# Gate loads issued earlier, the last z block cut in two, z's banks exchanged and the gelu products moved, in a hybrid attention/recurrence/MoE layer

## Chip, cores and metric

One core of one Trainium2 chip runs the whole layer as one program. The metric is device time in microseconds (us) of an execution. All arithmetic is float32 (some of it in the fp32r form for the attention keys and queries).

## What is computed

The layer takes 512 latent tokens and 128 context tokens of width 1024 (640 tokens, five tiles of 128) and computes, once:

```python
sh1, sc1, g1, sh2, sc2, g2 = silu(cvec) @ w_mod + b_mod          # six rows of 1024, for latent and for context
h  = rms_norm(x, norm1) * (1 + sc1) + sh1
z  = h @ w_in                       # columns: q 512, k 128, v 128, xr 512, gb 512
q, k = rms_norm(q), rms_norm(k); latent tokens also get rotary positions
attn = softmax(q k^T / 8) v         # 8 heads of 64, 2 key heads; latent: own 512 keys + 128 cached; context: own 128
xc  = conv4(xr)                     # along the tokens, per channel
r, i = sigmoid(xc @ lru_wa + ba), sigmoid(xc @ lru_wx + bx)       # per direction, blocks of 64 x 64
h_t = a_t h_{t-1} + sqrt(1 - a_t^2) i_t xc_t,   a = exp(8 r log_sigmoid(lambda))      # both directions
rec = (forward + backward) * gelu(gb)
x = x + g1 * (concat(attn, rec) @ w_out)
x = x + g2 * moe(modulated rms_norm(x))     # top 1 of 4 groups, in it top 2 of 8 experts, SwiGLU, 256 wide
```

## The kernel before

Each engine has its own hand-written instruction stream (`pe`, `act`, `dve`, `pool`, `sp` for the DMA queue of SyncE), and semaphores join them. Nothing is planned at run time before the experts: the order in each stream is the order in the code. Engine and DMA issue are in order: an instruction of ScalarE that waits also holds back the DMAs written after it in the same stream.

**The front (0 to 63 us).** SyncE loads the token rows, then `w_mod` in blocks: eight half blocks for the first two modulation rows (semaphores `wm_in[0..3]`), a block of `w_in`, eight more half blocks (`wm_in[4]` and `wm_in[5]`), another block of `w_in`, and then whole blocks of 1 MB numbered from 8, each two issued when TensorE has finished with their places. TensorE forms the silu(c) products with them (`first_modulation`, L1399, in two halves), turns the normalised rows (`x_turn`, L1375), turns modulation rows into columns (`mod_turn`, L1408), and begins the projection of the recurrent columns (`z`, L1465): block m of 128 columns, part 0 the 512 latent tokens and part 1 the 128 context tokens, each over eight chunks of the contraction; blocks 0 and 1 are done in two runs of four chunks, `fore` and `aft`, since VectorE scales the second four chunks of hT later. After blocks 0 and 1 come `gates(0)` to `gates(7)` (L1440), matrix products of xc with `gate_w`, between the other z blocks and the later modulation blocks (`modulation(n)`, L1387).

ScalarE's stream in the front is: the load of the identity; wait for the c rows; tanh of them (L516, it becomes silu(c)); eight small parameter loads into `prow` (L519, L523, L524), all turned by one TensorE transpose at L1417; the squares of the token rows; the eviction of half of the turned rows (L541); **then a wait for `wm_in[5]`, the last first-round blocks of w_mod**; the eight loads of the gate weights (L556), of the rope tables (L558, L559), of two gains and of the cached values (L560 to L562); and then the evictions of z blocks 0 and 1 (`z_evict`, L576). VectorE's convolution `conv(0)` (L938, L940) waits for the eviction, and `gates(0)` on TensorE waits for `gate_in` (the eight gate loads), for `conv(0)` and, in its second half, for z block 1's eviction.

**The middle (63 to 204 us).** z blocks 2 to 5, the gates, the qkv projection (`qkv`, L1477) of tiles in the order 4, 0, 1, 2, 3 with `turn(i)` (L1488), the transposes of a tile's normalised q and k, two tiles behind; and at its end z blocks 6 and 7 around `turn(3)` and `turn(4)`. `JOBS` numbers these works j = 0 to 12 (z0 to z5, q0 to q4, z6, z7); work j writes its wide part to PSUM bank `1 + j % 2` and its narrow one to bank 3. `free(j, part)` waits for the eviction of the work that used that bank two works earlier.

**Attention (204 to 278 us).** 40 units n (head by head, tiles 0 to 4). TensorE writes the scores of unit n (L1587) to banks 0 and 1 for even n and 2 and 3 for odd n; VectorE takes the maximum (L1079), ScalarE the exponential (L668), VectorE divides (L1085), TensorE transposes unit n-3 (L1596), ScalarE copies (L663), and TensorE multiplies by v four units together (L1614). The scores of units 0 and 1 wait for the evictions of the z blocks that lie in their banks (`z_ev`), those of unit n > 1 for the exponential of unit n-2. VectorE multiplies the recurrent result by the gelu branch (L1092, `mix_rec`, four times) after units 4, 8, 12 and 16. SyncE waits for all four (L402 and before) before it loads what lies in the same SBUF: the broadcast modulation rows (L406 to L413, `mod2_in`, needed at unit 37), the router's weights and tables (L416 to L420, `route_in`, needed at unit 38), and the first two experts (6 MB).

**After it.** Output projection (L1549), routing, and then steps over pairs of experts whose weights (3 MB each) come through a ring of six places; a place is refilled when the step that used it is done (L329, L332, L479).

Of the kernel before, what the change touches and what calls it, by code (L numbers as in the profile page):

```python
# [7 lines left out]
ACT = mybir.ActivationFunctionType  # L8
# [8 lines left out]
P = 128  # L17
D = 1024
DC = D // P
LAT = 512  # L20
CTX = 128
# [5 lines left out]
HEADS, KV, HD = 8, 2, 64  # L27
QK = HEADS + KV
QKVW = (QK + KV) * HD
QW = HEADS * HD  # L30
# [46 lines left out]
def build(nc, a):  # L77

    with ExitStack() as ctx:
# [430 lines left out]
        def _(act):  # L510
            step = chain(act, "act")
            rows = lambda v: v.rearrange("(c p) -> c p", p=P)
            act.dma_start(ident[:, :], a["k_ident"]).then_inc(S["ident_in"], 16)

            act.wait_ge(S["par_c"], 1)
            act.activation(small[:, C_TH:C_TH + 16], par[:, 0:16], ACT.Tanh, scale=0.5).then_inc(S["csil"], 1)  # L516
            for v, r in ((a["norm1"][0], R_N1), (a["conv_b"][0], R_CB)):
                n = v.shape[0] // P
                act.dma_start(prow[r:r + n, :], rows(v)).then_inc(S["par_in"], 16)  # L519
            for v, r in ((a["conv_w"][0], R_CW), (a["lru_ba"][0], R_BA), (a["lru_bx"][0], R_BX),  # L520
                         (a["lru_lambda"][0], R_LAM), (a["state_lru"][0, 0], R_ST)):
                n = v.shape[0] * v.shape[1] // P
                act.dma_start(prow[r:r + n, :], v.rearrange("k (c p) -> (k c) p", p=P)).then_inc(S["par_in"], 16)  # L523
            act.dma_start(prow[R_BM:ROWS, :], a["b_mod"][0, 0:WIDE].rearrange("(r p) -> r p", p=P)).then_inc(S["par_in"], 16)  # L524

            for t in range(NT):
                act.wait_ge(rows_in[t], 16)
# [17 lines left out]
            def mod_out(g):  # L545

                act.wait_ge(S["mod_ev"], g + 2)
                for v in range(2):
                    act.dma_start(a["mod_rows"][v, g * WIDE:(g + 1) * WIDE].rearrange("(q n) -> q n", q=4),
                                  msb[v:v + 97:32, :]).then_inc(S["mod_out"], 16)  # L550
            act.wait_ge(wm_in[5], 64)
            act.wait_ge(S["cleared"], 4)
            for k, w in enumerate((a["lru_wa"][0], a["lru_wx"][0])):
                for d in range(2):
# [9 lines left out]
            def z_evict(m, parts=(0, 1)):  # L564

                j = JOB["z", m]
                for k in parts:
                    bank, n = ((1 + j % 2, LAT), (6 if m == 1 else 3, CTX))[k]
                    if m < LC:
                        dst = xr[:, m, (LAT0, CTX0)[k]:(LAT0, CTX0)[k] + n]  # L570
                    else:
                        dst = gb[:, m - LC, k * LAT:k * LAT + n]
                    if m > LC + 1 and k == 0:
                        act.wait_ge(S["mod_ev"], m - LC + 1)
                    act.wait_ge(S["z_mm"], 2 * j + k + 1)
                    act.activation(dst, ps[:, bank, 0:n], ACT.Copy if m < 6 else ACT.Gelu_apprx_tanh)\  # L576
                       .then_inc(S["z_ev"], 1)
            def gates(u):
# [30 lines left out]
            def squares(i):  # L609
                j = JOB["q", i]  # L610
                act.wait_ge(S["z_mm"], 2 * j + 2)
                if i:
                    act.wait_ge(S["qss"], i)
                act.activation(sqv[:, 0:QW], ps[:, 1 + j % 2, :], ACT.Square).then_inc(S["qsq"], 1)
                act.activation(sqv[:, QW:QK * HD], ps[:, 3, 0:KV * HD], ACT.Square).then_inc(S["qsq"], 1)

            def q_out(i):
# [31 lines left out]
            z_evict(6, (0,))  # L649
            q_out(3)  # L650
            z_evict(6, (1,))
            z_evict(7, (0,))
            q_out(4)
            z_evict(7, (1,))

            for n in range(N + 8):
                m = n - 3
# [184 lines left out]
        def _(dve):  # L842
# [147 lines left out]
            def heads(i):  # L990
# [4 lines left out]
                   .then_inc(S["qss"], 1)  # L995
                dve.wait_ge(S["qrs"], i + 1)
                q0, q1, q2 = (qwork[:, b, :].rearrange("p (h n) -> p h n", h=QK) for b in range(3))
                parts = ((0, HEADS, 1 + j % 2), (HEADS, KV, 3))
                for lo, n, bank in parts:
                    dve.tensor_tensor(q0[:, lo:lo + n, :], ps[:, bank, 0:n * HD].rearrange("p (h n) -> p h n", h=n),  # L1000
                                      qkst[:, 1, lo:lo + n].unsqueeze(2).broadcast_to([P, n, HD]), ALU.mult)\
# [74 lines left out]
            for n in range(N + 1):  # L1076
                if n < N:
                    dve.wait_ge(S["s_mm"], n + 1)
                    step(dve.tensor_reduce(sm[:, 0, n:n + 1], scores(n), AXY, ALU.max))  # L1079
                    dve.tensor_scalar(sm[:, 1, n:n + 1], sm[:, 0, n:n + 1], -SCALE, None, ALU.mult).then_inc(S["nbias"], 1)  # L1080
                if 1 <= n <= N:
                    dve.wait_ge(S["prob"], n)
                    k = KEYS if n - 1 < HEADS * LT else CTX
                    step(dve.reciprocal(sm[:, 3, n - 1:n], sm[:, 2, n - 1:n]))
                    dve.tensor_scalar(prob[:, (n - 1) % 3, 0:k], prob[:, (n - 1) % 3, 0:k], sm[:, 3, n - 1:n], None, ALU.mult)\  # L1085
                       .then_inc(S["prob_n"], 1)
                if n in (4, 8, 12, 16):
                    m = n // 4 - 1
                    dve.wait_ge(S["gelu"], 1)
                    dve.wait_ge(S["z_ev"], 4 * LC)  # L1090
                    dve.wait_ge(S["z_mm"], 2 * len(JOBS))
                    dve.tensor_tensor(HM[:, LC + m, :], gb[:, m, :], xc[:, m, :], ALU.mult).then_inc(S["mix_rec"], 1)  # L1092
                if n == N - 2:
                    dve.wait_ge(S["mod2_in"], 16 * 10)
                    dve.wait_ge(S["route_in"], 16 * 6)
                    step(dve.memset(ones, 1.0))
                    dve.wait_ge(S["mrow_t"], 3)
                    step(dve.tensor_copy(mcol2, ps[:, 5, 256:256 + 5 * DC]))
                    dve.scalar_tensor_tensor(out=scalec, in0=scalec, scalar=1.0,
                                             in1=mcol2[:, 4 * DC:5 * DC].unsqueeze(1).broadcast_to([P, 2, DC]),  # L1100
                                             op0=ALU.add, op1=ALU.mult).then_inc(S["prepared"], 1)
                    dve.wait_ge(S["prepared"], 1)
# [262 lines left out]
        def _(pe):  # L1365
# [58 lines left out]
            first_modulation(6, 0)  # L1424
            x_turn(4)
            mod_turn(0)

            def gates(u):
                m, d = u // 2, u % 2
# [23 lines left out]
            def z(m, part, chunks=range(DC)):  # L1453

                j = JOB["z", m]
                lo, n, bank = ((0, LAT, 1 + j % 2), (LAT, CTX, 6 if m == 1 else 3))[part]
                if chunks[0] == 0:
                    if m % 2 == 0:
                        pe.wait_ge(w1_in[m // 2], 16)
                    if m >= 2:  # L1460
                        free(j, part)
                for c in chunks:
                    if m == 0:
                        pe.wait_ge(S["hT"], 2 * c + 1 + part)
                    ins = pe.matmul(ps[:, bank, 0:n], w1v[:, c, m * P:(m + 1) * P], HM[:, c, lo:lo + n],  # L1465
                                    start=(c == 0), stop=(c == DC - 1))
                if chunks[-1] == DC - 1:
                    ins.then_inc(S["z_mm"], 1)

            def qkv(i, part):  # L1470
                j, t = JOB["q", i], TILE[i]
                if i == 0:
                    pe.wait_ge(S["wqkv_in"], 64)
                lo, n, bank = ((0, QW, 1 + j % 2), (QW, QKVW - QW, 3))[part]
                free(j, part)
                for c in range(DC):
                    ins = pe.matmul(ps[:, bank, 0:n], HM[:, c, t * P:(t + 1) * P], wqv[:, c, lo:lo + n],  # L1477
# [57 lines left out]
            for i in range(2, NT):  # L1535
                qkv(i, 0)
                turn(i - 2)
                qkv(i, 1)
            for m, i in ((6, 3), (7, 4)):
                z(m, 0)  # L1540
                turn(i)
                z(m, 1)


            def project(t, half, chunks=range(DC)):
# [12 lines left out]
            for n in range(N + 7):  # L1558
# [19 lines left out]
                if n < N:  # L1578
                    t, h = n // HEADS, n % HEADS
                    g, b = h // (HEADS // KV), 2 * (n % 2)  # L1580
                    if n < 2:
                        pe.wait_ge(S["z_ev"], 4 * LC - 1 + n)
                    else:
                        pe.wait_ge(S["prob"], n - 1)
                    for lo, k, bank in ((0, HALF, b), (HALF, HALF, b + 1)) if t < LT else ((KEYS, CTX, b),):
# [269 lines left out]
```

## Time and profile before

| | |
|---|---|
| median of 3 runs | 637.49 us (637.21 to 638.04) |
| profiled execution, its own time | 639.4 us |
| its span | 637.4 us |
| TensorE busy | 597.0 us (94%) |
| VectorE busy | 352.5 us |
| ScalarE busy | 177.2 us |
| DMA, mean | 276 GB/s, 176.23 MB |

The span is the time from the first to the last recorded instruction; the execution's own time holds 2.0 us around it. "Busy" adds the durations of an engine's instructions. `PEclk` in a row of a stretch is the TensorE clock that was granted, as a share of 2.4 GHz: 1.00 is 2.4 GHz and 0.50 is 1.2 GHz. One float32 matrix product is shown as two instructions. "DMA share" may pass 1 a little. In rows of waits, `A <- B` reads "A sat idle until B ended".

### The profile page before, as it was taken

Reading aid. Unit: us, or ns where it says so; the run is one execution under the profiler, and the core shown is the slowest. Engines: PE = TensorE matmul, PEld = TensorE weight load, DVE = VectorE, ACT = ScalarE, POOL = GpSimd, SP = SyncE. Lnnn points to the kernel's source line nnn. Section 1 sums busy time; section 2 is a strip of 40 time slices with the busy share of each in tenths; the row PEclk is TensorE's granted clock in tenths of the full one; section 3 lists DMA queues with packets and bytes.
Section 4 is the critical chain, followed back from the end, with each engine's and each line's share of the span. In section 5 each row is a group of like instructions: output and inputs, shape, how many; then the busy total and the mean of one; then the engine's idle time right before and its main releaser. Section 6 shows DMA issues by size and latency. Waiting matters only on the chain.

```text
span 637.4 us, 9456 instructions
## 1 busy us (share of the span) xinstructions
PE 597.0 (94%) x3309; PEld 332.6 (52%) x3310; DVE 352.5 (55%) x786; ACT 177.2 (28%) x369; POOL 94.6 (15%) x131
## 2 busy tenths in 40 slices
PE   3997999999999899999999989999999999689887
PEld 1543455456656677645555545555555555345443
DVE  1743799766564987764666883433334334312446
ACT  4201687811134777731111101100110110000000
POOL 4000011121243000000000111122122121201200
PEclk9898999999999999999999999999999999988999
DMA  8999543540009809719213959999999999999867
GB/s 307 375 362 357 215 140 138 214 174 1 1 20 265 319 23 244 320 54 414 93 67 121 385 174 386 419 419 417 420 419 414 418 420 418 421 420 418 331 251 287
DMA packets 48129, 176.23 MB, mean 276 GB/s; under 512 B 10972, under 2 KB 18152, under 8 KB 34400
## 3 DMA queue, kind: packets, MB, share of 16 engines
q1 hardware_dynamic: 36848, 154.86, 62.2%
q0 software_dynamic: 6688, 15.58, 7.0%
q10 hardware_dynamic: 4560, 5.35, 2.5%
q8 instruction: 21, 0.34, 0.2%
q14 instruction: 12, 0.10, 0.0%
HBM read 163.31 MB, written 21.14 MB: 289 GB/s over the span
## 4 chain that ended last, share of the span: by engine, by line
PE 71%; DMA 11%; SPq 7%; DVE 5%; ACTq 2%; issue 2%; ACT 1%; POOL 1%; POOLq 0%; DVEq 0%
PE ps L1732 16%; PE ps L1549 11%; PE ps L1465 8%; PE ps L1748 7%; PE ps L1477 5%; DMA expert_w<-exp_w_up 5%; PE ps L1587 4%; PE ps L1614 4%; PE ps L1440 3%; SPq L358 3%; PE ps L1596 3%; SPq L329 2%; PE ps L1700 2%; DMA w<-w_mod 2%; ACTq L556 2%; DMA gate_w<-lru_wx 2%
## 5 line engine op out<-in xcount | busy, mean ns | idle before, releaser
L1732 PE MATMUL ps<-expert_w,hT_mixT 128*64 128x256 f32 x1120 | 136.8, 394 | 11.1 <-DMA expert_w<-exp_w_up 10.9
L1732 PEld LDWEIGHTS ps<-expert_w,hT_mixT 128*64 128x64 f32 x1120 | 84.7, 137 | 67.4 <-issue 21.2
L1465 PE MATMUL ps<-hT_mixT,w 128*128 128x128 f32 (+1 forms) x256 | 74.3, 444 | 2.2 <-DVE hT_mixT L915 2.2
L1549 PE MATMUL ps<-w,hT_mixT 128*128 128x512 f32 x160 | 71.9, 597 | 0.0
L1748 PE MATMUL ps<-expert_w,w 128*64 128x512 f32 x280 | 65.8, 598 | 0.0
L738 ACT ACTIVATE w<-ps 128x128 f32<-128x128 f32 x36 | 10.0, 278 | 193.1 <-PE ps L1732 193.1
L1465 PEld LDWEIGHTS ps<-hT_mixT,w 128*128 128x128 f32 x256 | 39.5, 193 | 37.1 <-issue 33.9
L1301 DVE SCALAR_TENSOR_TENSOR w<-w,ps 128x128 f32<-128x128 f32 x36 | 10.3, 288 | 86.8 <-ACT w L738 86.8
L1319 DVE TENSOR_TENSOR w<-ps,w 128x1024 f32<-128x1024 f32 x18 | 22.0, 1225 | 59.9 <-PE ps L1748 59.9
L1477 PE MATMUL ps<-w_qkv,hT_mixT 128*128 128x512 f32 (+1 forms) x160 | 53.2, 488 | 0.2 <-DVE v_tok L1003 0.2
L1549 PEld LDWEIGHTS ps<-w,hT_mixT 128*128 128x128 f32 x160 | 29.1, 191 | 29.9 <-issue 29.7
L1477 PEld LDWEIGHTS ps<-w_qkv,hT_mixT 128*128 128x128 f32 x160 | 29.8, 190 | 22.1 <-issue 19.7
L1748 PEld LDWEIGHTS ps<-expert_w,w 128*64 128x64 f32 x280 | 19.0, 136 | 33.0 <-issue 30.8
L1079 DVE TENSOR_REDUCE softmax_stat<-ps 128x1 f32<-128x640 f32 (+1 forms) x40 | 28.6, 716 | 11.9 <-PE ps L1587 11.9
L1587 PE MATMUL ps<-k_stack,q_stack 128*128 128x320 f32 (+1 forms) x144 | 30.6, 331 | 3.2 <-ACT q_work L668 3.2
L831 POOL DMA_INDIRECT y_rows<-w,slot_row_now x17 | 23.9, 1409 | 55.2 <-DVE w L1319 53.0
L1587 PEld LDWEIGHTS ps<-k_stack,q_stack 128*128 128x128 f32 x144 | 21.3, 188 | 16.7 <-issue 11.5
L668 ACT ACTIVATE q_work<-ps,softmax_stat 128x640 f32<-128x640 f32 (+1 forms) x40 | 28.3, 708 | 4.3 <-DVE softmax_stat L1080 3.8
L663 ACT ACTIVATE w_qkv<-ps 128x640 f32<-128x640 f32 (+1 forms) x40 | 24.7, 618 | 14.5 <-PE ps L1596 14.2
L815 POOL DMA_INDIRECT w<-h_rows,slot_token_now x17 | 17.6, 1036 | 67.1 <-PE ps L1700 67.1
L1614 PE MATMUL ps<-w_qkv,v_tok 128*64 128x256 f32 x168 | 25.6, 400 | 0.0
L1596 PE MATMUL ps<-ident,q_work 128*128 128x128 f32 x168 | 25.2, 274 | 0.0
(285 smaller groups left out, 766.6 us busy)
## 6 DMA issues: line engine op xcount, KB each, us to landing
expert_w<-exp_w_down SPq DMA_DIRECT2D x31, 1024.0 KB, 19.4
expert_w<-exp_w_gate SPq DMA_DIRECT2D x29, 1024.0 KB, 15.0
expert_w<-exp_w_up SPq DMA_DIRECT2D x29, 1024.0 KB, 17.9
w_mod_ring<-w_mod SPq DMA_DIRECT2D x14, 1024.0 KB, 6.5
y_rows<-zero_rows POOLq DMA_DIRECT2D x10, 512.0 KB, 9.3
expert_w<-y_rows SPq DMA_DIRECT2D x10, 512.0 KB, 8.9
recurrence<-w_mod SPq DMA_DIRECT2D x8, 512.0 KB, 10.6
w<-w_in SPq DMA_DIRECT2D x4, 1024.0 KB, 14.6
```

The costliest lines, as they stand in the source:

```text
L663: act.activation(probT[:, m % HEADS, 0:k], wide[:, 4 * 512:4 * 512 + k], ACT.Copy).then_inc(S["pT_a"], 1)
L668: act.activation(probs(n), scores(n), ACT.Exp, scale=SCALE, bias=sm[:, 1, n:n + 1], accum_out=sm[:, 2, n:n + 1]).then_inc(S["prob"], 1)
L831: pool.indirect_dma_start(a["y_rows"], bass.IndirectOffsetOnAxis(pidc[:, 0:1], 0), y, None, bounds_check=TOP * TOK - 1, oob_is_err=False). ...
L1079: step(dve.tensor_reduce(sm[:, 0, n:n + 1], scores(n), AXY, ALU.max))
L1465: ins = pe.matmul(ps[:, bank, 0:n], w1v[:, c, m * P:(m + 1) * P], HM[:, c, lo:lo + n], start=(c == 0), stop=(c == DC - 1))
L1477: ins = pe.matmul(ps[:, bank, 0:n], HM[:, c, t * P:(t + 1) * P], wqv[:, c, lo:lo + n], start=(c == 0), stop=(c == DC - 1))
L1549: ins = pe.matmul(ps[:, 2 * (t % 2) + half, :], HM[:, c, t * P:(t + 1) * P], w1v[:, c, half * 512:(half + 1) * 512], start=(c == 0), stop= ...
L1587: ins = pe.matmul(ps[:, bank, 0:k], qs[:, h, t * P:(t + 1) * P], ks[:, g, s, lo:lo + k], start=(s == 0), stop=(s == 1))
L1596: ins = pe.transpose(ps[:, 4 + i // 4, (i % 4) * P:(i % 4 + 1) * P], prob[:, m % 3, i * P:(i + 1) * P], ident[:, :])
L1614: ins = pe.matmul(out.rearrange("p (b n) -> p b n", b=2), vt[:, i if t < LT else NT, g * HD:(g + 1) * HD], probT[:, 4 * g + e:4 * g + 4:2, ...
L1732: ins = pe.matmul(ps[r, 2 + k, 0:2 * P].rearrange("p (k f) -> p k f", k=2), xT[:, c, r], gate_up(i)[:, :, c, k:FF:FC], start=(c == 0), sto ...
L1748: ins = pe.matmul(ps[r, 5 + half, :].rearrange("p (a n) -> p a n", a=4), actT[:, c, r], down(i, c, half), start=(c == 0), stop=(c == FC - 1))
```

## The change

Six edits:

1. ScalarE's stream: the loads of norm1, conv_b and of the first 2048 entries of b_mod are issued before the wait and the tanh of L516; the other five parameter loads stay after it.
2. ScalarE's stream: the wait for `wm_in[5]` ahead of the gate loads is taken out.
3. TensorE: one matrix product 128x512 of the identity with the first token rows, into bank 5, which nothing reads, is added after `mod_turn(0)`.
4. The wide part of work j goes to bank `2 - j % 2` instead of `1 + j % 2`, in all streams. z6 so lies in bank 1 and z7 in bank 2.
5. z7's wide part is cut in two: four chunks before `turn(4)`, and the other four after z7's narrow part. ScalarE evicts z7's narrow part first and its wide part last; the scores of unit 0 wait for 13 z evictions (through z6's wide part) instead of 15, those of unit 1 for all 16 as before.
6. VectorE's four gelu products stand after units 12, 16, 20 and 24 instead of 4, 8, 12 and 16.

```diff
             act.dma_start(ident[:, :], a["k_ident"]).then_inc(S["ident_in"], 16)
 
+            for v, r in ((a["norm1"][0], R_N1), (a["conv_b"][0], R_CB), (a["b_mod"][0, 0:WIDE], R_BM)):
+                n = v.shape[0] // P
+                act.dma_start(prow[r:r + n, :], rows(v)).then_inc(S["par_in"], 16)
             act.wait_ge(S["par_c"], 1)
             act.activation(small[:, C_TH:C_TH + 16], par[:, 0:16], ACT.Tanh, scale=0.5).then_inc(S["csil"], 1)
-            for v, r in ((a["norm1"][0], R_N1), (a["conv_b"][0], R_CB)):
-                n = v.shape[0] // P
-                act.dma_start(prow[r:r + n, :], rows(v)).then_inc(S["par_in"], 16)
...
-            act.dma_start(prow[R_BM:ROWS, :], a["b_mod"][0, 0:WIDE].rearrange("(r p) -> r p", p=P)).then_inc(S["par_in"], 16)
...
-            act.wait_ge(wm_in[5], 64)
             act.wait_ge(S["cleared"], 4)
...
-                    bank, n = ((1 + j % 2, LAT), (6 if m == 1 else 3, CTX))[k]
+                    bank, n = ((2 - j % 2, LAT), (6 if m == 1 else 3, CTX))[k]
...
-                    act.wait_ge(S["z_mm"], 2 * j + k + 1)
+                    act.wait_ge(S["z_mm"], 2 * j + (1 - k if m == UNITS - 1 else k) + 1)
...
-            z_evict(7, (0,))
             q_out(4)
             z_evict(7, (1,))
+            z_evict(7, (0,))
...
-                if n in (4, 8, 12, 16):
-                    m = n // 4 - 1
+                if n in (12, 16, 20, 24):
+                    m = n // 4 - 3
...
             mod_turn(0)
+            pe.matmul(ps[:, 5, :], ident[:, :], X[:, 0, 0:512], start=True, stop=True)
...
-            for m, i in ((6, 3), (7, 4)):
-                z(m, 0)
-                turn(i)
-                z(m, 1)
+            z(6, 0)
+            turn(3)
+            z(6, 1)
+            z(7, 0, fore)
+            turn(4)
+            z(7, 1)
+            z(7, 0, aft)
...
-                        pe.wait_ge(S["z_ev"], 4 * LC - 1 + n)
+                        pe.wait_ge(S["z_ev"], 4 * LC - 3 if n == 0 else 4 * LC)
```

## Rows read from the trace of the kernel before

**Rows 1.** Waits of TensorE, whole span: us in total, times, longest.
```profile
PE ps L1732 <- DMA expert_w<-exp_w_up: 10.9, 4, 6.1
...
PE ps L1440 <- DMA gate_w<-lru_wx: 3.6, 1, 3.6
PE ps L1587 <- ACT q_work L668: 3.2, 5, 1.4
```

**Rows 2.** Chain that ended last, in order of time: start, us, what.
```profile
25.07 12.44 DMA w<-w_mod
...
49.03 10.13 DMA gate_w<-lru_wx
...
68.75 2.16 PE ps L1440 x8
```

**Rows 3.** Timeline 24 to 80 us: start, us, what, idle before it.
```profile
26.13 0.60 ACT L541 ACTIVATE hT_mixT<-ps 128x512 f32<-128x512 f32 x1 [1.42 <-PE ps L1375]
...
28.08 6.26 PE L1465 MATMUL ps<-hT_mixT,w 128*128 128x512 f32 x16 [1.14 <-DVE hT_mixT L915]
...
37.53 2.68 ACTq L556 DMA_DIRECT2D gate_w<-lru_wa  x4
...
39.75 1.07 PE L1399 MATMUL ps<-w_mod_ring,silu_c 128*32 128x512 f32 x8
...
44.60 4.59 PE L1465 MATMUL ps<-hT_mixT,w 128*128 128x512 f32 x16 [1.05 <-DVE hT_mixT L915]
...
49.12 1.92 PE L1387 MATMUL ps<-w_qkv,silu_c 128*32 128x512 f32 x16
...
53.25 0.77 ACT L576 ACTIVATE xr_pad<-ps 128x512 f32<-128x512 f32 x2 [26.53 <-DMA w_mod_ring<-w_mod]
...
54.89 3.11 DVE L940 SCALAR_TENSOR_TENSOR xc<-xr_pad,par_cols,xc 128x512 f32<-128x512 f32 x6
...
59.21 4.03 PE L1440 MATMUL ps<-xc,gate_w 128*128 128x512 f32 x8 [3.64 <-DMA gate_w<-lru_wx]
```

**Rows 4.** Stretches of the front: length, busy us by engine, PEclk, DMA share, GB/s.
```profile
30.00:31.00 1.00, 1.00 (x2) 0.41 (x2) 0.90 (x6) 0.00 (x0) 0.00 (x0) 0.50 1.05 387
...
60.00:61.00 1.00, 1.00 (x4) 0.52 (x3) 0.00 (x0) 0.00 (x0) 0.00 (x0) 0.50 1.03 391
```

**Rows 5.** DMA 38 to 56 us: queue's packets, MB, share; issues with us to landing.
```profile
q10 hardware_dynamic: 2240, 0.64, 19.2%
...
gate_w<-lru_wa ACTq DMA_DIRECT2D x4, 64.0 KB, 7.1
gate_w<-lru_wx ACTq DMA_DIRECT2D x4, 64.0 KB, 11.7
```

**Rows 6.** Timeline 183 to 226 us.
```profile
200.76 0.60 ACT L576 ACTIVATE gelu_gb<-ps 128x512 f32<-128x512 f32 x1 [6.65 <-PE ps L1465]
...
203.80 0.28 ACT L576 ACTIVATE gelu_gb<-ps 128x128 f32<-128x128 f32 x1 [0.70 <-PE ps L1465]
...
212.00 0.82 DVE L1092 TENSOR_TENSOR hT_mixT<-gelu_gb,xc 128x640 f32<-128x640 f32 x1
...
212.74 0.81 DVE L1079 TENSOR_REDUCE softmax_stat<-ps 128x1 f32<-128x640 f32 x1
...
214.77 0.86 PE L1587 MATMUL ps<-k_stack,q_stack 128*128 128x320 f32 x4 [0.84 <-ACT q_work L668]
```

**Rows 7.** Chain, attention's products with v: start, us, what.
```profile
224.28 1.01 PE ps L1614 x8
...
232.37 1.01 PE ps L1614 x8
```

**Rows 8.** Timeline 236 to 276 us: SyncE's queue, then VectorE.
```profile
236.76 1.76 SPq L406 DMA_DIRECT2D mod_bcast<-mod_rows  x4
...
249.09 0.43 SPq L420 DMA_DIRECT2D routing_table<-k_table  x1
...
275.73 0.17 DVE L1096 MEMSET silu_c<- 128x128 f32 x1
```

More of the change, by code:

```diff
@@ L613, in squares @@
                     act.wait_ge(S["qss"], i)
-                act.activation(sqv[:, 0:QW], ps[:, 1 + j % 2, :], ACT.Square).then_inc(S["qsq"], 1)
+                act.activation(sqv[:, 0:QW], ps[:, 2 - j % 2, :], ACT.Square).then_inc(S["qsq"], 1)
                 act.activation(sqv[:, QW:QK * HD], ps[:, 3, 0:KV * HD], ACT.Square).then_inc(S["qsq"], 1)
@@ L997, in heads @@
                 q0, q1, q2 = (qwork[:, b, :].rearrange("p (h n) -> p h n", h=QK) for b in range(3))
-                parts = ((0, HEADS, 1 + j % 2), (HEADS, KV, 3))
+                parts = ((0, HEADS, 2 - j % 2), (HEADS, KV, 3))
                 for lo, n, bank in parts:
@@ L1455, in z @@
                 j = JOB["z", m]
-                lo, n, bank = ((0, LAT, 1 + j % 2), (LAT, CTX, 6 if m == 1 else 3))[part]
+                lo, n, bank = ((0, LAT, 2 - j % 2), (LAT, CTX, 6 if m == 1 else 3))[part]
                 if chunks[0] == 0:
@@ L1473, in qkv @@
                     pe.wait_ge(S["wqkv_in"], 64)
-                lo, n, bank = ((0, QW, 1 + j % 2), (QW, QKVW - QW, 3))[part]
+                lo, n, bank = ((0, QW, 2 - j % 2), (QW, QKVW - QW, 3))[part]
                 free(j, part)
```

## The prediction, made before the changed kernel ran

> **What bounds the kernel now.** I first read the stretches of the whole span: TensorE is busy in nearly every microsecond from 63 to 350, so what matters is where it is not. The list of TensorE's waits [rows 1] names three places worth over 3 us that the change could reach (a fourth, for the very first w_mod block at 15 us, lies before all that it touches). The longest, 10.9 us, is in the expert steps, where the weights come by DMA. That stretch is bound by the weight stream, but its refills begin only when the first expert step has used its weights; it starts with TensorE and moves with it. The second, 3.64 us at L1440, is `gates(0)` waiting for the gate weights, and the chain shows why they are late [rows 2, 3]: ScalarE's stream stood until the last first-round w_mod block had landed at 37.5, issued the eight gate loads from 37.53 on, and the last landed at 59.2. The third is the start of attention, 3.2 us in five pieces, where TensorE waits for exponentials and these for VectorE.
>
> From 59 to 204 us TensorE has no idle time but 0.2 us, and the loads it wants there are issued as it frees their places. So a microsecond won before 63 us should be a microsecond at the end, as long as the other engines, which are started by TensorE, and the weight stream keep up. The profiled execution took 639.4 us, 2.0 more than its span of 637.4; the median of the runs shown is 637.49. I work out differences in the span and take them off the median.
>
> **Edit 2, the wait taken out.** After the last eviction of turned rows ScalarE is free at 26.7 us [rows 3], and the wait ends at 37.5: the gate loads are issued 10.8 us earlier. Their issue and that of the five loads behind them filled the time from 37.53 to the eviction at 53.2 [rows 3]; the same 15.6 us from 26.8 end at 42.4. The last gate load, which took until 59.2, then lands near 48.4. So `gates(0)` no longer waits for it. What is late next? TensorE's own work: it had finished what stands before `gates(0)` at 55.57 (59.21 less 3.64). And `conv(0)`: it ended at 58.0 (54.89 + 3.11) [rows 3], which is itself late, since ScalarE could evict z block 0 only at 53.25, after its DMA issues, though TensorE had finished the block at 49.1. With the queue free at 42.4 the eviction starts with the block's last product, the convolution's 3.95 us (54.05 to 58.0) begin near 50.1, and end near 54.1, before 55.57. So the whole wait goes: **-3.64 us**. Of the loads behind, the rope tables and gains also come earlier, which only gives VectorE slack.
>
> **The clock behind that wait.** After the 3.64 us gap the eight instructions of `gates(0)` took 4.03 us, most of it at a granted clock of 0.50, 1.2 GHz [rows 3, 4]; the same eight of `gates(1)` took 2.16 us at 2.4 GHz [rows 2]. Without a gap before them I count them at 2.16: **-1.87 us**. Bounds: 0 if the clock falls there anyway, -1.87 if not; I take the latter, since TensorE was busy at 2.4 GHz for the 11 us before the gap.
>
> **Edit 3, the extra product.** After `mod_turn(0)` TensorE stood still from 26.94 to 28.08, and one microsecond into the next work the clock fell to 0.50, from about 29.0 to 32.6 [rows 4]. The sixteen instructions of the first run of z block 0 took 6.26 us; the same sixteen of its second run, also behind VectorE's scaling, 4.59 us [rows 3]. The extra product takes 0.86 us at 2.4 GHz and fits in the gap of 1.14. If it keeps the clock, TensorE is 1.67 us earlier at 34; if not, 0, or, at 1.2 GHz, 1.7 us in a gap of 1.14: +0.6. For: the gap left is under 0.3 us. Against: after the second `mod_turn` there is the same gap of 1.05 us before 44.6, and no fall, so the fall is not certain in either direction. I take -1.67, with TensorE ready for the second `wm_in[5]` product (39.75 before) at 38.1.
>
> **What edit 2 costs there.** The gate loads now run beside the w_mod half blocks. On the queue of ScalarE 2240 packets took 19.2% of 18 us, 3.46 us of all sixteen engines [rows 5], 1.54 us for a thousand. The eight gate loads are lines of 256 bytes, 2048 packets: 3.2 us. The DMA engines are full already (share 1.05) [rows 4], so each packet served before 37.5 delays `wm_in[5]`. Of loads issued from 26.8 at 0.67 us each, four land 7.1 us later, by 36, and four after 11.7 us [rows 5]: some six of eight loads' packets go before 37.5, 2.4 us. Bounds 0 and 3.2. So `wm_in[5]` lands at 37.5 + 2.4 = 39.9 and TensorE, ready at 38.1, goes on at 39.9 + 0.1 = 40.0 instead of 39.75: edits 2 and 3 together give **+0.25 us** at this point. That is, I expect the clock's gain to be eaten by the contention, whichever of the two is larger by a little. The w_mod blocks 8 and 9, used at 49.12 and 50.1 [rows 3], were issued from 28.65 with a median of 13.9 us to landing (the second about 48); 2.4 us for the gate packets not yet served then leaves them at about 50: no wait, or a few tenths.
>
> The row shows two queues on full engines. The Trainium skill has a rule for it, "DMA: Bandwidth & Descriptors", section "Queues, rings and completion order": each DMA engine takes turns between queues that have work, a whole packet of several descriptors at a time. By it the small loads get their full turn at once, and the w_mod delay would be the upper bound, 3.2 us: the sum would be 0.8 us worse.
>
> **Further down the stream.** DMA stayed full until about 72 us, when w_mod blocks 12 and 13 had landed; TensorE used them at 78.3 and 79.2. With 5.3 us taken off this is 73.0 and 73.9: still behind. A gain over 6 us in the front would begin to wait here.
>
> **Edits 4, 5 and 6, the start of attention.** z6, turns and z7 are the same instructions in another order and TensorE had no gap among them, so scores 0 still start at 203.5. Before, z7's narrow part was evicted last, 0.28 us, and the table load for the exponential followed [rows 6]. Now its wide part is last: 0.60 us as at 200.76 [rows 6]. The table load and the first exponential come 0.31 us later: **+0.31** (bounds 0 and 0.35; unit 1's scores wait for the same eviction, ready at 204.4 when they need it at 204.38). Fewer evictions before scores 0 give nothing: they had begun without a wait. From there VectorE sets the pace of 1.58 us a unit up to the product after unit 4, which pushed the next maximum from 212.00 to 212.74 and, through its exponential, TensorE's scores at 214.77 (0.84 idle) [rows 6]; then TensorE is the bound. Without the product **-0.74 us**. The products after units 12 to 24 fall where TensorE takes 2.02 us a unit (8.09 us for four [rows 7]) against VectorE's 1.58: 0.44 us of slack a unit covers 0.74 us in two units.
>
> What waits for the products later: SyncE's loads of the modulation rows, router and first experts, 8 units x 2.02 = 16.2 us later. Before, they were issued from 236.76 to 249.5, the table landing 3.4 us later, at 252.5; now 252.9 to 268.7. VectorE wants all of it at 275.73 [rows 8], 7.0 us later; TensorE wants the first group, which was issued 7 us before the last, 2.6 us before VectorE: more to spare. The two experts land near 285 instead of 269, far ahead of the first expert step at 380.
>
> **At nothing.** Edit 1: the tanh comes about 0.3 us later, silu(c) at about 6.2 instead of 5.84; TensorE needs it at 15.36, when w_mod lands. The cost would be that 0.3 if the cover went. Edit 4 moves no work.
>
> **The sum.** -3.64 - 1.87 + 0.25 + 0.31 - 0.74 = -5.69 us in the span, 631.7. Taken off the median: **631.8 us**.
>
> **Rivals.**
> - *The stream does not mind the gate loads.* If they delay `wm_in[5]` by under 0.6 us, the clock's 1.67 us remain: -3.64 - 1.87 - 1.67 - 0.43 = -7.6, 629.9. For it: 0.5 MB is little; against: the share of 1.05, and the limit at 72 us.
> - *The wait moves to w_mod and takes the clock with it.* A gap of 2 us at 38 to 40 us could do what the gaps at 27 and 55 did: about 3.5 us at 1.2 GHz, 1.7 us lost, and w_mod block 9 late by 1 us. -5.7 + 2.7 = -3.0: 634.5. For: both falls stood behind a gap of 1.1 us or more; against: after the gaps before 44.6 none.
> - *It does not do what it says.* The convolution, not the gate load, holds `gates(0)`: if ScalarE's issue is pushed back by the full engines until past 48 us, evictions and `conv(0)` stay, `gates(0)` starts at 58.05, the clock still falls: -1.16 - 0.43 = -1.6, 635.9. Against: 5.8 us of margin.
> - *Slower: the late products starve the end of attention.* The loads need to take 7 us longer than the 15.8 they took before TensorE waits at unit 37, and 7 + 5.7 = 12.7 us longer before the kernel is slower. If they took twice as long (the engines full of something else), it would be 15.8 - 7 = +8.8, less 5.7: +3.1, 640.6. Against: nothing else is on the queues then.
>
> **Chances.** Forecast 0.53, no contention 0.16, wait moved 0.16, convolution 0.08, late products 0.07. The forecast's own range is 630.6 to 633.2. The range of 8 in 10 takes in both neighbours with their costs: 629.5 to 635.2. A change under 0.2% (1.3 us) is about what a measurement here cannot tell from none. Faster: 0.53 + 0.16 + 0.16 and 0.03 of the convolution case, 0.88; within: 0.05 of that case and 0.02 of the last, 0.07; slower 0.05.
>
> **What would show it.** The wait of L1440 for `gate_w` gone and `gates(0)` at 2.4 GHz in about 2.2 us, starting near 55.8. A new wait of TensorE at L1399 for w_mod between 38 and 40 us, of 1 to 2.5 us. Clock 1.00 from 28 to 33 us. ScalarE's DMA issues done by about 43 us. The fifth wait of L1587 in attention (0.84 us) nearly gone, and no wait at L1562 or L1096. From 75 us on all starts earlier by 5 to 6 us. Wrong would be: a clock at 0.50 in the gap's wake at 40 us, a wait at L1387 near 50 us, or a difference at 375 us that is not the one at 75 us.

## The result and the profile after

The changed kernel takes 633.46 us (median of 4 runs, 632.69 to 634.28) against 637.76 of the kernel before in the same comparison: ratio 0.993, interval 0.9914 to 0.9946, 4.3 us less. The forecast was 631.8, 5.7 us less; the time lies in its range of 8 in 10 (629.5 to 635.2) and 0.3 us outside the forecast's own range (630.6 to 633.2).

The two profiled executions differ by more, 630.5 against 637.4 us of span. That difference is more than the change: the profiled execution of before is one of the longest of that kernel (its own time 639.4, runs of that kernel go from 634.6 to 640.2 in these comparisons), that of the changed kernel the fastest of its four. The difference splits up like this. Each row is the time from one mark to the next, and a mark is the start of an instruction that both traces have:

```
stretch                                        before    after     diff
start to first w_mod product                    15.36    13.32    -2.04
to gates(0)                                     43.85    42.47    -1.38
to turn(3)                                     131.49   129.75    -1.74
to the first product with v                     25.50    25.38    -0.12
to the first expert step                       163.76   164.18    +0.42
to the end                                     257.44   255.40    -2.04
```

The first and the last line also differ from execution to execution of kernels that should not differ there; how far the change has a part in them is taken up below. The next rows are the waits of TensorE in the changed kernel (us in total, times, longest), against [rows 1]:

```profile
PE ps L1734 <- DMA expert_w<-exp_w_up: 11.2, 4, 5.8
...
PE ps L1397 <- DMA w<-w_mod: 2.8, 2, 2.2
PE ps L1589 <- ACT q_work L666: 2.6, 4, 1.3
```

The wait for `gate_w` is gone, and one for w_mod of 2.2 us is new. The timeline of the front (start, us, what, idle before it) is to be read against [rows 3]; the line numbers are one or two lower than before:

```profile
23.85 2.71 ACTq L554 DMA_DIRECT2D gate_w<-lru_wa  x4
24.52 1.10 PE L1425 MATMUL ps<-x_tok,ident 128*128 128x512 f32 x2
...
25.80 4.56 PE L1464 MATMUL ps<-hT_mixT,w 128*128 128x512 f32 x16 [0.18 <-DVE hT_mixT L913]
...
34.62 0.53 ACTq L560 DMA_DIRECT2D v_tok<-cache_v  x1
38.43 1.06 PE L1397 MATMUL ps<-w_mod_ring,silu_c 128*32 128x512 f32 x8 [2.17 <-DMA w<-w_mod]
...
43.28 6.29 PE L1464 MATMUL ps<-hT_mixT,w 128*128 128x512 f32 x16 [1.05 <-DVE hT_mixT L913]
48.78 0.60 ACT L574 ACTIVATE xr_pad<-ps 128x512 f32<-128x512 f32 x1 [24.34 <-PE ps L1464]
...
50.76 3.11 DVE L938 SCALAR_TENSOR_TENSOR xc<-xr_pad,par_cols,xc 128x512 f32<-128x512 f32 x6
...
55.79 2.33 PE L1439 MATMUL ps<-xc,gate_w 128*128 128x512 f32 x8
```

Read down: ScalarE issues the gate loads from 23.85 (the eight take 6.2 us, before 12.3) and is done with all its loads at 35.2; the extra product sits at 24.52, takes 1.10 us and leaves 0.18 of the gap, and z block 0's first run takes 4.56 us instead of 6.26; then TensorE stands for 2.17 us until `wm_in[5]`; and z block 0's second run, 4.59 us before, now takes 6.29. The stretches around it (length, busy us by engine, PEclk, DMA share, GB/s) show why, against [rows 4]:

```profile
30.00:31.00 1.00, 0.65 (x8) 0.36 (x10) 0.83 (x6) 0.00 (x0) 0.00 (x0) 1.00 1.07 343
...
43.00:44.00 1.00, 0.71 (x1) 0.31 (x2) 1.00 (x4) 0.00 (x0) 0.00 (x0) 0.76 1.02 405
44.00:45.00 1.00, 1.00 (x3) 0.37 (x2) 1.00 (x4) 0.00 (x0) 0.00 (x0) 0.50 1.03 415
...
60.00:61.00 1.00, 1.00 (x3) 0.52 (x4) 0.32 (x2) 1.00 (x2) 0.00 (x0) 1.00 1.02 399
```

The clock holds at 30 us and at 60 us, where it was at 1.2 GHz before. It falls to 1.2 GHz between 43 and 44 us instead, just after the gap of 1.05 us and five us after the new wait. In the DMA of 24 to 38 us, against [rows 5], the gate loads now share the engines with w_mod (the queue's packets, MB and share; issues with KB each and us to landing):

```profile
q10 hardware_dynamic: 1716, 0.42, 14.2%
...
w<-w_mod SPq DMA_DIRECT2D x1, 512.0 KB, 14.6
gate_w<-lru_wa ACTq DMA_DIRECT2D x4, 64.0 KB, 8.2
gate_w<-lru_wx ACTq DMA_DIRECT2D x4, 64.0 KB, 12.1
```

The last w_mod half block, 12.4 us to landing before [rows 2], takes 14.6. The start of attention, against [rows 6]:

```profile
198.04 1.15 PE L1589 MATMUL ps<-k_stack,q_stack 128*128 128x320 f32 x4
...
198.70 0.60 ACT L574 ACTIVATE gelu_gb<-ps 128x512 f32<-128x512 f32 x1 [3.22 <-PE ps L1464]
...
199.31 1.28 ACT L666 ACT_TABLE_LOAD   x1
200.61 0.79 ACT L666 ACTIVATE q_work<-ps,softmax_stat 128x640 f32<-128x640 f32 x1
...
201.72 1.00 DVE L1083 TENSOR_SCALAR q_work<-q_work,softmax_stat 128x640 f32<-128x640 f32 x1
```

and the loads behind the gelu products, against [rows 8]:

```profile
247.66 1.76 SPq L406 DMA_DIRECT2D mod_bcast<-mod_rows  x4
...
259.80 0.43 SPq L420 DMA_DIRECT2D routing_table<-k_table  x1
```

VectorE used them at 270.45, 10.65 us after the last issue. TensorE's rate in attention is unchanged [rows 7]: 8.09 us for four units here too (210.92 to 219.01).

### The profile page after: what moved, and what is told of

It is laid out like the page before. It is cut to its first block, busy times and chain, and to the rows that moved or that the text cites. A ratio compares the mean times of both kernels' runs of the same rounds, so it can differ in the third digit from the quotient of the medians.

```text
span 630.5 us, 9459 instructions
## 1 busy us (share of the span) xinstructions
PE 596.3 (95%) x3311; PEld 333.1 (53%) x3312; DVE 352.5 (56%) x786; ACT 177.5 (28%) x369; POOL 94.4 (15%) x131
## 4 chain that ended last, share of the span: by engine, by line
PE 75%; DMA 13%; SPq 5%; DVE 4%; ACT 2%; issue 1%; POOL 1%; POOLq 0%; DVEq 0%; ACTq 0%
PE ps L1734 17%; PE ps L1551 11%; PE ps L1464 10%; DMA expert_w<-exp_w_up 10%; PE ps L1750 7%; PE ps L1476 6%; PE ps L1616 4%; PE ps L1589 4%; SPq L358 3%; PE ps L1439 3%; PE ps L1598 3%; DMA w<-w_mod 2%; PE ps L1702 2%; PE ps L1385 2%; PE ps L1652 1%; PE ps L1794 1%
## 5 line engine op out<-in xcount | busy, mean ns | idle before, releaser
L1464 PE MATMUL ps<-hT_mixT,w 128*128 128x512 f32 (+1 forms) x256 | 74.3, 445 | 1.2 <-DVE hT_mixT L913 1.2
L829 POOL DMA_INDIRECT y_rows<-w,slot_row_now x17 | 23.9, 1408 | 55.8 <-DVE w L1317 53.4
L661 ACT ACTIVATE w_qkv<-ps 128x640 f32<-128x640 f32 (+1 forms) x40 | 24.7, 619 | 14.2 <-PE ps L1598 13.8
L1616 PE MATMUL ps<-w_qkv,v_tok 128*64 128x256 f32 x168 | 25.6, 400 | 0.0
L1598 PE MATMUL ps<-ident,q_work 128*128 128x128 f32 x168 | 25.2, 275 | 0.0
```

Source lines behind the costliest of these rows:

```text
L661: act.activation(probT[:, m % HEADS, 0:k], wide[:, 4 * 512:4 * 512 + k], ACT.Copy).then_inc(S["pT_a"], 1)
L829: pool.indirect_dma_start(a["y_rows"], bass.IndirectOffsetOnAxis(pidc[:, 0:1], 0), y, None, bounds_check=TOP * TOK - 1, oob_is_err=False). ...
L1598: ins = pe.transpose(ps[:, 4 + i // 4, (i % 4) * P:(i % 4 + 1) * P], prob[:, m % 3, i * P:(i + 1) * P], ident[:, :])
L1616: ins = pe.matmul(out.rearrange("p (b n) -> p b n", b=2), vt[:, i if t < LT else NT, g * HD:(g + 1) * HD], probT[:, 4 * g + e:4 * g + 4:2, ...
```

## The experiments

All kernels of this section also state bounds for the step numbers that engines load into registers; e1 and e11 are the controls for that. Each ratio is the kernel's time over that of the kernel before in the same comparison, with its 95% interval, and of each kernel one execution was profiled.

**e1: the kernel before, with bounds.**

```diff
-                lo = pe.value_load(first[0:1, bass.ds(q, 1)])
+                lo = pe.value_load(first[0:1, bass.ds(q, 1)], min_val=0, max_val=MOST)
```

> The kernel before, with one addition that all kernels of these experiments carry: the step numbers that engines load into registers are loaded with stated bounds. Theory A (the first 15 us differ because ScalarE's small loads were moved): within 0.1% of before, and the first w_mod product starts near 15.4 us again. Theory B (the profiled execution of before was by chance 1.9 us slow, its own 639.4 against a median of 637.5): the first w_mod product starts near 13.4 us here too, and the span is near 635.5.

Measured: ratio 0.9986 (0.997 to 1.0001), 12 runs from 635.3 to 639.5 us. The first w_mod product started at 14.36, between the numbers of the two theories, and the span was 637.5, so this one execution decides for neither. Single executions of one kernel differ by 4 us, so start times in two traces are not compared by themselves; distances between marks of one trace are the better measure.

**e2: edit 1 alone.**

```diff
+            for v, r in ((a["norm1"][0], R_N1), (a["conv_b"][0], R_CB), (a["b_mod"][0, 0:WIDE], R_BM)):
...
             act.wait_ge(S["par_c"], 1)
             act.activation(small[:, C_TH:C_TH + 16], par[:, 0:16], ACT.Tanh, scale=0.5).then_inc(S["csil"], 1)
```

> Only edit 1 (norm1, conv_b and b_mod loaded before the tanh). Theory A: the first w_mod product at 13.3 instead of 15.4 us, and 1 to 2 us less in the whole: ratio 0.997 to 0.998. Theory B and my prediction: no difference, ratio 1.000, the first product where e1 has it.

Measured: 1.0 (0.9982 to 1.0017). Edit 1 by itself gives nothing that can be measured in the time. Over all traces the first product starts anywhere from 13.2 to 15.4 us. In the trace of e2 the clock did not fall at 28 us although there was no extra product, TensorE was early at `wm_in[5]`, and it lost all of that again at the gate loads, with the longest wait seen there in any trace (TensorE's waits):

```profile
PE ps L1439 <- DMA gate_w<-lru_wx: 5.2, 1, 5.2
```

**e3: edits 2 and 3.**

```diff
-            act.wait_ge(wm_in[5], 64)
...
             mod_turn(0)
+            pe.matmul(ps[:, 5, :], ident[:, :], X[:, 0, 0:512], start=True, stop=True)
```

> Edits 2 and 3 only: the wait for wm_in[5] out, the extra product in. My prediction gave -5.3 us (0.9917). If the wait moves to w_mod at 38 us and the clock falls behind it, as the changed kernel's trace shows, -3.3 to -3.7 us: 0.9945. gates(0) starts without a wait either way, in 2.2 us.

Measured: 0.9933 (0.9903 to 0.9963), the ratio of the whole change. The timeline has the wait at `wm_in[5]`, but no fall behind it:

```profile
39.38 1.06 PE L1398 MATMUL ps<-w_mod_ring,silu_c 128*32 128x512 f32 x8 [2.13 <-DMA w<-w_mod]
...
44.23 4.59 PE L1465 MATMUL ps<-hT_mixT,w 128*128 128x512 f32 x16 [1.05 <-DVE hT_mixT L914]
```

**e4: edits 4, 5 and 6.**

```diff
-                    bank, n = ((1 + j % 2, LAT), (6 if m == 1 else 3, CTX))[k]
+                    bank, n = ((2 - j % 2, LAT), (6 if m == 1 else 3, CTX))[k]
...
-                if n in (4, 8, 12, 16):
+                if n in (12, 16, 20, 24):
```

> Edits 4, 5 and 6 only: banks, the last z block in two, products after units 12 to 24. Predicted -0.43 us; the changed kernel's trace shows -0.1 to -0.2 there. Both: ratio 0.999 to 1.000. If the later loads of modulation rows, router and experts cost something, it is above 1.001, with a wait of TensorE or VectorE at units 37 and 38.

Measured: 0.9999 (0.9983 to 1.0015), and no wait for the later loads at units 37 and 38. Together with e3 this places the gain in the front.

**e5: the changed kernel, wait kept.**

```diff
+            act.wait_ge(wm_in[5], 64)
             act.wait_ge(S["cleared"], 4)
```

> The changed kernel with the wait for wm_in[5] ahead of the gate loads put back (edits 1, 3, 4, 5, 6 stay). Theory A (the gain is edit 2's alone, since gates(0) starts when the gate loads land): gates(0) waits 4 to 5.5 us again, starts at 57.5 to 59, and the time is that of before, 0.999 to 1.001, whether or not the product keeps the clock at 28 us. Theory B (the extra product earns its 1.7 us by itself): 0.997, -1.7 us.

Measured: 0.9997 (0.9982 to 1.0012). The clock held at 28 us, and nothing came of it (timeline of TensorE):

```profile
28.06 4.56 PE L1465 MATMUL ps<-hT_mixT,w 128*128 128x512 f32 x16 [0.18 <-DVE hT_mixT L914]
...
57.83 3.89 PE L1440 MATMUL ps<-xc,gate_w 128*128 128x512 f32 x8 [3.97 <-DMA gate_w<-lru_wx]
```

**e6: the changed kernel, product out.**

```diff
             mod_turn(0)
-            pe.matmul(ps[:, 5, :], ident[:, :], X[:, 0, 0:512], start=True, stop=True)
```

> The changed kernel without the extra matrix product (edit 3 out). Theory A (TensorE waits for wm_in[5] at 38 to 39 us anyway, so a faster start only lengthens that wait): the wait at L1399's line is 2.1 us if the clock holds at 28 us and 0.4 us if it falls, the first product behind it starts at the same time, and the ratio is that of the changed kernel, 0.993. Theory B: without it the kernel loses 1.7 us, 0.9957.

Measured: 0.9922 (0.9893 to 0.995); theory A holds, with a wait of 0.82 us where it had 0.4:

```profile
25.68 6.26 PE L1463 MATMUL ps<-hT_mixT,w 128*128 128x512 f32 x16 [1.14 <-DVE hT_mixT L913]
...
38.25 1.06 PE L1397 MATMUL ps<-w_mod_ring,silu_c 128*32 128x512 f32 x8 [0.82 <-DMA w<-w_mod]
...
43.10 4.59 PE L1463 MATMUL ps<-hT_mixT,w 128*128 128x512 f32 x16 [1.05 <-DVE hT_mixT L913]
...
53.91 2.33 PE L1438 MATMUL ps<-xc,gate_w 128*128 128x512 f32 x8
```

With the clock fallen at 28 us TensorE comes 1.2 us later (37.43 instead of 36.26) to a wait that ends at about the same time (38.25 and 38.43), and `gates(0)` starts earlier than in the changed kernel, because the clock does not fall behind the wait.

**e7: the wait filled.**

```diff
             z(1, 0, fore)
+            for _ in range(2):
+                pe.matmul(ps[:, 5, :], ident[:, :], X[:, 0, 0:512], start=True, stop=True)
             first_modulation(4, 1)
```

> The changed kernel with two more such products before the first product that needs wm_in[5], 1.7 us of work in the wait of 2.1 us. If that wait sometimes takes the clock with it (the trace of the changed kernel has 0.50 from 43.5 to 46.5 us, edits 2 and 3 alone do not have it), no fall there and 0.990 to 0.993; if the fall comes by chance with the gap after the second mod_turn, no difference, 0.993.

Measured: 0.9936 (0.9912 to 0.996). In the timeline the wait is 0.55 us and there is no fall, but the ratio is not better than the changed kernel's; the six runs do not resolve 1.7 us.

```profile
38.69 1.06 PE L1397 MATMUL ps<-w_mod_ring,silu_c 128*32 128x512 f32 x8 [0.55 <-DMA w<-w_mod]
```

**e8: the wait between the gate loads and the rope loads.**

```diff
+            act.wait_ge(wm_in[5], 64)
             act.dma_start(rope[:, 0, :, :], a["k_cos"]).then_inc(S["attn_in"], 16)
```

> The changed kernel with the wait for wm_in[5] back, but between the eight gate loads and the five loads behind them (rope tables, gains, cached v). If small loads delay wm_in[5] in proportion to their packets, it lands 0.5 to 1 us earlier than in the changed kernel, TensorE's wait there falls from 2.1 to 1.3 us, and the ratio is 0.9915 to 0.993. If the gate loads (2048 packets) do nearly all the delay, 0.993. If the later loads push conv(0) back: ScalarE is free for the eviction at 49 us only if their issue ends by then; past 50 us gates(0) would be late and the ratio 0.995.

Measured: 0.9945 (0.9925 to 0.9965), the wait at `wm_in[5]` 2.19 us as with all loads early. Holding back the five loads behind changes nothing at this point, so the delay comes from the gate weights. It could hardly be otherwise: ScalarE's queue had 1716 packets served from 24 to 38 us in the changed kernel and 1688 here, so the five loads had barely begun in either, and what they would cost if they were served earlier stays open. Here the clock fell 1.1 us behind the end of the wait, at 39.7 us:

```profile
39.48 1.73 PE L1398 MATMUL ps<-w,silu_c 128*32 128x512 f32 x8
```

**e9: edit 2 alone**, the removed line of e3 without the product.

> Edit 2 alone: only the wait for wm_in[5] is out. Theory (all of the gain is this edit's): 0.992 to 0.994, the same as all six; gates(0) starts 40.5 to 42.5 us after the first w_mod product, against 43.4 to 44.5 with the wait. If the extra product or the attention edits earn something, 0.995 or more.

Measured: 0.9922 (0.9898 to 0.9947). One removed line gives all of the gain that can be measured. Its timeline of TensorE has no wait at `wm_in[5]` and none before `gates(0)`; a wait of half a microsecond for a later w_mod block is new:

```profile
38.37 1.06 PE L1398 MATMUL ps<-w_mod_ring,silu_c 128*32 128x512 f32 x8
...
54.13 2.33 PE L1439 MATMUL ps<-xc,gate_w 128*128 128x512 f32 x8
...
72.99 1.06 PE L1386 MATMUL ps<-w_mod_ring,silu_c 128*32 128x512 f32 x8 [0.51 <-DMA w_mod_ring<-w_mod]
```

**e10: edits 2 and 6.**

> Edits 2 and 6: the wait out and the gelu products after units 12 to 24, the z blocks, banks and evictions as before. If the cut of z7 costs about what the later products give (my reading of the start of attention), this is 0.7 us better than e9 and the fastest of all: 0.991 to 0.993. The first product with v comes about 24.7 us after turn(3), against 25.5 before and 25.4 with all edits.

Measured: 0.993 (0.9905 to 0.9956), not told apart from e9. The first product with v came as expected, 24.86 us after turn(3) (chain: start, us, what):

```profile
184.04 1.31 PE ps L1487 x12
...
208.90 1.01 PE ps L1613 x8
```

**e11: all six edits, with bounds.**

> The changed kernel with stated bounds on the loaded step numbers, a control for e6 to e10: 0.993 as measured without them; between 0.9915 and 0.9945.

Measured: 0.9923 (0.9898 to 0.9947). Its trace has the clock fall twice, the first time in the wait of 2.30 us itself, at 38.25, and the second time at the second run of z block 0:

```profile
38.52 1.93 PE L1397 MATMUL ps<-w_mod_ring,silu_c 128*32 128x512 f32 x8 [2.30 <-DMA w<-w_mod]
...
44.90 6.29 PE L1464 MATMUL ps<-hT_mixT,w 128*128 128x512 f32 x16 [1.05 <-DVE hT_mixT L913]
```

**e12: edits 4 and 5, one execution.**

> Edits 4 and 5 only, one look: banks exchanged, z7 in two, evicted wide part last. Predicted +0.31 us at the first exponential; if the changed kernel's trace is typical it is more, and the first product with v comes 26.0 to 26.3 us after turn(3) instead of 25.5.

Measured: one time of 639.58 us; the first product with v 26.12 us after turn(3), in the chain:

```profile
189.18 1.31 PE ps L1488 x12
...
215.30 1.01 PE ps L1617 x8
```

Where the 0.6 us go is seen in the timelines of the start of attention, of the kernel before:

```profile
205.43 0.79 ACT L668 ACTIVATE q_work<-ps,softmax_stat 128x640 f32<-128x640 f32 x1
...
205.93 2.60 POOL L794 DMA_DIRECT2D y_rows<-zero_rows  x3 [10.52 <-issue]
...
206.55 0.55 DVE L1085 TENSOR_SCALAR q_work<-q_work,softmax_stat 128x640 f32<-128x640 f32 x1
```

and of e12:

```profile
204.25 0.79 ACT L668 ACTIVATE q_work<-ps,softmax_stat 128x640 f32<-128x640 f32 x1
204.41 2.60 POOL L794 DMA_DIRECT2D y_rows<-zero_rows  x3 [10.52 <-issue]
...
205.37 1.08 DVE L1085 TENSOR_SCALAR q_work<-q_work,softmax_stat 128x640 f32<-128x640 f32 x1
```

Counted from turn(3), which starts at 190.54 and 189.01 in these timelines, the first exponential comes after 14.89 us before and after 15.24 in e12, 0.35 later. VectorE's first division (L1085) then takes 1.08 us instead of 0.55, and that is the rest: VectorE comes to the next scores 0.3 us later still.

The marks of all traces together, in us. "First product" is the first w_mod product; the next column is the time from it to `gates(0)`, and a "late fall" is one of the clock behind `wm_in[5]`:

```
                                first    gates(0)     first run   wait at     late
kernel                         product  after it     z block 0   wm_in[5]    fall
before                          15.36     43.85        6.26        -          -
e1                              14.36     44.31        6.26        -          -
e2  edit 1                      13.98     44.52        4.56        0.78       -
e4  edits 4, 5, 6               14.15     43.68        4.56        -          -
e5  all but 2 (product in)      14.42     43.41        4.56        -          -
e12 edits 4, 5                  13.68     43.95        6.26        -          -
changed (product in)            13.32     42.47        4.56        2.17      yes
e11 (product in)                13.41     43.99        4.56        2.30      twice
e8  (product in)                13.38     42.49        4.56        2.19      yes
e3  (product in)                14.07     40.96        4.56        2.13       -
e7  (product in, wait filled)   13.69     40.66        4.56        0.55       -
e6  product out                 13.23     40.68        6.26        0.82       -
e9  edit 2                      14.49     39.64        4.56        -          -
e10 edits 2, 6                  14.45     39.82        6.26        -          -
```

## Why the prediction was right, and where it was not

**The wait taken out, -3.64: right, and nearly all there is.** With the wait `gates(0)` starts 43.4 to 44.5 us after the first w_mod product in six traces, without it 39.6 to 44.0 in eight. e9 has the whole gain with this edit alone, e5 none with the other five. The named order of what is late next held too: `conv(0)` ended at 53.87, TensorE came at 55.79. ScalarE's issue took 11.3 us instead of 15.6. That `gates(0)` started at 55.79, where I had named 55.8, is luck: this execution was 2.0 us early at the first product, and that hid the fall of the clock that I had not counted.

**The clock behind it, -1.87: right.** The eight instructions take 2.33 us in every trace without the wait and 3.89 to 4.63 in the six with it; turn(3) comes 129.8 us after `gates(0)` where it came 131.5.

**The extra product, -1.67: the mechanism right, its worth eaten as forecast.** The first run took 4.56 us in all six traces with the product; of the eight without it five have 6.26, so three kept the clock without help. The start of the product behind `wm_in[5]` came 25.1 us after the first w_mod product against 24.4 before: +0.7, where I had +0.25.

**The contention, +2.4: right in size.** The last w_mod half block takes 14.6 us to landing against 12.4: 2.2 us. The queue's own row gives the same size: 1716 packets took 14.2% of 14 us, 2.0 us of all sixteen engines. That is 1.2 us for a thousand, where I had 1.54 from [rows 5]. The Trainium skill's rule, "DMA: Bandwidth & Descriptors", section "Queues, rings and completion order", is that each DMA engine takes turns between queues that have work. I had read it as the upper bound, 3.2 us; the row agrees with the direction and stays below that bound. The delay is not the same in every execution: the median of the last two half blocks is 14.1 to 14.3 us in six traces without the wait, but 12.6 in e9 and 13.3 in e10, against 11.6 to 12.7 in the six with it.

**The step that failed: the sum had no term for the clock behind the new wait.** I gave that case as a rival, 0.16, and set it against the forecast as if it were one or the other. In the four traces with wait out, product in and the wait unfilled, it fell in three (changed kernel, e8, e11; in e11 twice), each fall worth 1.5 to 1.7 us; in the three traces without the product, whose wait is 0.8 us or none, never.

The earlier TensorE comes to `wm_in[5]`, the longer it stands there. That the longer stand is what brings the clock down is argued from these seven traces and not shown. In the changed kernel the fall came five us behind the wait, and in e3 the same stand of 2.13 us had none. The extra product is also not the only thing that brings TensorE there early: the three traces with a fall all have edit 1 as well, and e3 does not. The first product comes at 13.6 us on average in the seven traces with edit 1 and at 14.4 in the seven without. No experiment took edit 1 alone out of the changed kernel.

Averaged over the four traces `gates(0)` comes 42.5 us after the first product, 1.5 us before the mean of 43.95 with the wait; without the product it is 40.05, 3.9 us before. With 1.5 in the place of 3.64 - 0.25 = 3.39, and the clock's 1.75 and 0.1 of the attention, these traces make -3.3 us; the runs say -4.3 (interval -3.4 to -5.5) and e11 -4.9. Two things can make up the difference. Counted from the start of the span, `gates(0)` comes 2.3 us sooner and not 1.5 (means 56.0 and 58.3), which holds if the earlier first product is a part of the change. And the last stretch, from the first expert step to the end, takes 256.5 us on average in the six traces with the wait and 255.2 in the eight without; my forecast let that stretch move as a whole. Neither is told apart from chance here. That the whole change is slower than edit 2 alone is what the traces suggest and what the ratios, 0.993 and 0.9923 against 0.9922, neither show nor exclude.

**The start of attention, +0.31 - 0.74: one term right, one too small.** From turn(3) to the first product with v: 25.50 before, 26.12 with the cut of z7 alone (e12), 24.86 with the later products and no cut (e10), 25.38 with both. The later products give -0.64. The cut costs +0.62, twice my term. Half of it is what I counted: the first exponential comes 0.35 us later. The other half is VectorE's first division, 1.08 us instead of 0.55, which I had left as it was; part of the added 0.53 us falls into the time in which VectorE had waited for the next scores. It took 0.99 to 1.09 us in six of the eight traces with the cut and 0.55 to 0.61 in the other eight. GpSimd issues DMAs at that time, and the division is slow in just those traces in which it starts 0.96 us or more after GpSimd's first issue (0.94 or less in the others); that the two are connected is not tested. Net -0.1 instead of -0.43 by the profiled executions; the seven traces with all three edits have 25.2 to 25.9, on average 25.5, the five without any 25.5 to 25.8, on average 25.6. In e4's ratio it is nothing.

**Further down the stream: borne out.** I wrote that a gain over about 6 us in the front would begin to wait for w_mod blocks 12 and 13, at 73.0. e9, with `gates(0)` 5.1 us sooner than before, waits there for 0.51 us, at 72.99.

**The later loads, no cost: right.** The last is issued at 259.80, the first is needed at 270.45; with the 3.4 us of landing 7 us are to spare, as worked out.

**Edit 1, nothing: right by e2's ratio.** Whether it brings the first product forward, as the averages above suggest, stays open.

**Base.** My sum was taken off the median, and that was needed: the profiled execution of before lay 1.9 us above it.

## What to carry to other kernels

A wait in an issuing engine's stream can keep small loads out of a big stream's way. Whether it is worth having depends on which of the two is late at its user, so look at both. Here the small loads were late, and taking the wait out gave all of the gain. An edit that only brings an engine earlier to a transfer gains nothing there, and here the longer stand came with falls of TensorE's clock. Filling the stand kept the clock in the one trace of it (e7), but no gain in the time was measured. Where executions of one kernel spread by 4 us, compare distances between marks of one trace, not the marks themselves, and judge a gain under a quarter per cent by several traces.

## What the runs showed of the hardware

- The granted clock fell to 1.2 GHz behind stands of TensorE of only 1.1 us, in 5 of 8 traces, where products with four columns went before; it stayed down for 3 to 4 us, and 1.7 us were lost. At stands of 2.1 to 2.3 us it fell in 2 of 4 (e8 and e11). The gap of 1.05 us before the second run of z block 0, also behind four-column products, had no fall in twelve of fourteen traces; the two with one (the changed kernel and e11) had a stand of over 2 us some 5 us before it.
- Packets of 256 bytes beside a full stream, 1716 of them served from 24 to 38 us, delayed a block of that stream by 2.2 us, 1.3 us for a thousand.
- The same eight loads held ScalarE's stream for 12.3 us when issued from 37.5 us and for 6.2 us when issued from 23.9 us.
- A VectorE division of 128x640 took 1.0 to 1.1 us instead of 0.55 in six of fourteen traces, all with GpSimd issuing DMAs beside it; in the other eight GpSimd issued too, but the division began earlier after its first issue.
- The first 512 KB block of w_mod was used from 13.2 to 15.4 us in fourteen traces of kernels whose loads up to there are alike but for the small ones of edit 1; what sets it was not found. Nor was what makes the time from the first expert step to the end vary from 254.3 to 257.4 us.
